# Chunk outputs of a decay recurrence: 64x64x64 products in two quarters of the array for block-diagonal 128x128x128 ones

## What was changed

For each chunk and each of the three terms there are now two products instead of one: head 0 with rows 0 to 63 and columns 0 to 63 of the tiles, into partitions 0 to 63 of bank 1, and head 1 with rows and columns 64 to 127, into partitions 64 to 127 of bank 2. Chunks are the outer loop, and both heads are finished in the last chunk. The output is then already in the layout [channel, token], so the two sums become two copies of 64 partitions by 512 elements.

```diff
-                    for g in range(2):
-                        for q in range(4):
-                            i = 4 * g + q
-                            pe.matmul(bank[1 + g][:, col(q)], st[:, i, :], kr[:, i, 1, :], start=True, stop=False)
-                            pe.matmul(bank[1 + g][:, col(q)], vt[:, i, :], ak[:, i, 1, :], start=False, stop=False)
-                            ins = pe.matmul(bank[1 + g][:, col(q)], us[:, i, :], an[:, i, 1, :], start=False, stop=True)
-                        ins.then_inc(S["ot"], 1)
+                    for i in range(NCH):
+                        for term in range(3):
+                            for g in range(2):
+                                r = slice(g * CR, (g + 1) * CR)
+                                lhs, rhs_ = ((st[r, i, r], kr[r, i, 1, r]), (vt[r, i, r], ak[r, i, 1, r]), (us[r, i, r], an[r, i, 1, r]))[term]
+                                ins = pe.matmul(bank[1 + g][r, i * CR:(i + 1) * CR], lhs, rhs_, start=term == 0, stop=term == 2)
+                                if i == NCH - 1 and term == 2:
+                                    ins.then_inc(S["ot"], 1)
                     W(pe, "o", 2)
                     pe.matmul(bank[6][:], self.con("ones64"), o, start=True, stop=True).then_inc(S["m1"], 1)
...
                     for g in range(2):
                         W(dve, "ot", g + 1)
-                        dve.tensor_reduce(o[:, g * 256:(g + 1) * 256].rearrange("p (c t) -> p c t", t=CR),
-                                          bank[1 + g][:].rearrange("p (c g t) -> p c t g", g=2, t=CR), AX, ALU.add).then_inc(S["o"], 1)
+                        dve.tensor_copy(o[g * CR:(g + 1) * CR, :], bank[1 + g][g * CR:(g + 1) * CR, :]).then_inc(S["o"], 1)
```

## The computation

```python
def rwkv7_scan(r, w, k, v, kk, b):
    def step(state, inp):
        r_t, w_t, k_t, v_t, kk_t, b_t = inp
        sa = jnp.einsum('bhvk,bhk->bhv', state, kk_t)
        state = (state * w_t[:, :, None, :] - sa[..., None] * b_t[:, :, None, :]
                 + v_t[..., None] * k_t[:, :, None, :])
        return state, jnp.einsum('bhvk,bhk->bhv', state, r_t)
...
    o = rwkv7_scan(r_h, w_h, k_h, v_h, kk, kk * a_h)
    mean = jnp.mean(o, axis=-1, keepdims=True)
    var = jnp.mean(jnp.square(o - mean), axis=-1, keepdims=True)
    o = ((o - mean) * lax.rsqrt(var + RWKV_GN_EPS)).reshape(bsz, T, D_A) * lnx_w + lnx_b
```

## Baseline

| | |
|---|---|
| time, median of 3 runs | 1664.06 us (1659.09 to 1664.29) |
| the profiled execution: span | 1660.7 us |
| the three runs one by one | 1664.29, 1659.09, 1664.06 us |
| TensorE busy | 1425.9 us, 86% of the span |
| TensorE weight loads | 884.3 us, 53% |
| VectorE busy | 571.7 us, 34% |
| ScalarE busy | 441.7 us, 27% |
| GpSimd busy | 108.3 us, 7% |

### One profiled run, no edit

The page is one execution under the profiler, slowest core; times in us unless marked ns, Lnnn a source line. Parts: engine busy times, 40 slices in busy tenths (PEclk is TensorE's granted clock), DMA queues, the critical chain, the costliest instruction groups (busy, mean ns, idle before and its releaser), DMA issues. The chain is left out here.

```text
span 1660.7 us, 16379 instructions
## 1 busy us (share of the span) xinstructions
PE 1425.9 (86%) x5969; PEld 884.3 (53%) x5969; DVE 571.7 (34%) x1020; ACT 441.7 (27%) x728; POOL 108.3 (7%) x158
## 2 busy tenths in 40 slices
PE   5997978979785999999998997699859999999960
PEld 3444747556474554857658566345534554554520
DVE  3237254261721005455364553222341211211117
ACT  4154343242331024424244153011201111111102
POOL 0000000000000001001010010000011122122110
PEclk9997989989885999999999998799959999999985
DMA  5100010000000201000010000460038998998907
GB/s 204 43 1 0 1 40 0 0 0 0 0 1 15 75 0 39 1 26 13 0 36 2 0 0 1 177 232 38 26 105 295 323 337 314 317 317 314 334 26 315
DMA packets 114247, 164.71 MB, mean 99 GB/s; under 512 B 12086, under 2 KB 97436, under 8 KB 108956
## 3 DMA queue, kind: packets, MB, share of 16 engines
q1 hardware_dynamic: 104988, 147.33, 25.5%
q0 software_dynamic: 9216, 16.80, 2.7%
HBM read 155.71 MB, written 25.17 MB: 109 GB/s over the span
## 5 line engine op out<-in xcount | busy, mean ns | idle before, releaser
L675 PE MATMUL bank<-hT_or_x,gdn_w 128*128 128x512 f32 x384 | 175.5, 594 | 2.1 <-ACT gdn_raw L574 2.1
L1377 PE MATMUL bank<-rt_w_out,mixT 128*128 128x512 f32 x256 | 114.4, 607 | 5.4 <-DMA rt_w_out<-w_out 5.4
L1672 PE MATMUL bank<-w_gate_up_early,ex_xt 128*128 128x512 f32 x256 | 115.7, 606 | 1.8 <-DVE ex_xt L1774 1.8
L1672 PE MATMUL bank<-mixT,ex_xt 128*128 128x512 f32 x256 | 112.5, 592 | 0.0
L675 PEld LDWEIGHTS bank<-hT_or_x,gdn_w 128*128 128x128 f32 x384 | 68.6, 191 | 68.1 <-issue 64.5
L1741 ACT ACTIVATE ex_xt<-bank 128x512 f32<-128x512 f32 x32 | 19.1, 597 | 291.6 <-PE bank L1666 291.6
L991 PE MATMUL bank<-hT_or_x,rwkv_w 128*128 (+1 forms) x192 | 91.0, 593 | 0.0
L1377 PEld LDWEIGHTS bank<-rt_w_out,mixT 128*128 128x128 f32 x256 | 49.3, 195 | 66.1 <-issue 59.2
L1672 PEld LDWEIGHTS bank<-w_gate_up_early,ex_xt 128*128 128x128 f32 x256 | 49.7, 195 | 64.4 <-issue 64.4
L1672 PEld LDWEIGHTS bank<-mixT,ex_xt 128*128 128x128 f32 x256 | 48.7, 190 | 61.2 <-issue 61.2
L1790 DVE COPY ex_hid_t<-bank 128x256 f32<-128x256 f32 x32 | 13.6, 424 | 186.7 <-PE bank L1677 186.7
(11 more groups left out here) (388 smaller groups left out, 2258.3 us busy)
## 6 DMA issues: line engine op xcount, KB each, us to landing
w_gate_up_early<-moe_w_gate SPq DMA_DIRECT2D x16, 1024.0 KB, 5.8
w_gate_up_early<-moe_w_up SPq DMA_DIRECT2D x16, 1024.0 KB, 10.3
w_down_early<-moe_w_down SPq DMA_DIRECT2D x16, 1024.0 KB, 12.2
mixT<-moe_w_gate SPq DMA_DIRECT2D x16, 1024.0 KB, 5.8
mixT<-moe_w_up SPq DMA_DIRECT2D x16, 1024.0 KB, 10.4
ex_w_down<-moe_w_down SPq DMA_DIRECT2D x16, 1024.0 KB, 12.2
fin_y<-expert_rows SPq DMA_DIRECT2D x8, 1024.0 KB, 12.9
gdn_w<-w_in SPq DMA_DIRECT2D x12, 512.0 KB, 3.6
```

The source lines that it names most:

```text
L675: ins = pe.matmul(self.bank[b0 + half][:], wqkv[:, m, kt, :], self.hT[:, kt, half * HALF:(half + 1) * HALF], start=kt == 0, stop=kt == KT - 1)
L1377: ins = pe.matmul(bank[2 * (i % 2) + half][:], self.mixT[:, kt, i * P:(i + 1) * P], wo[:, kt, half * HALF:(half + 1) * HALF], start=kt == ...
L1672: ins = pe.matmul(bank[gb][:], xt[:, b, kt, :], W[w][0][:, kt, :], start=kt == 0, stop=kt == KT - 1)
```

## Measured

The kernel needs nearly the same time, 0.39% less.

| | before | after |
|---|---|---|
| median | 1663.11 us (1659.09 to 1664.29, 6 runs) | 1656.89 us (1653.04 to 1658.77, 6 runs) |
| ratio | | 0.9961, 95% interval 0.9948 to 0.9975 |
| span of the profiled execution | 1660.7 us | 1655.3 us |
| TensorE busy | 1425.9 us | 1416.0 us |

A forecast was written before the change was run, and what follows sets the result against it. The exposed stretch between recurrence and head norm, with weight loads pacing its products, was taken to set the change: 1.4 us gained by partial overlap, 0.7 lost to copies, times four, -2.8 us, giving 1661 us, between 1652 and 1682.

The forecast's parts named there:

- within 0.3%: Whole kernel: time within 0.3% of before, chance 0.40; faster by more had 0.34, slower by more 0.26.
- the case of full overlap: Chunk products: both quarters run fully side by side, 2.8 us a body; (-2.7 + 0.7) x 4 = -8, 1656 us.
- Nothing hides the stretch between the recurrence and the head norm, and it counts four times: Last recurrence step to head norm: products, head sum and norm's first product run exposed, so one pass's change counts four times.
- A pass with half of the weight columns and half of the streamed ones costs half of 0.115 us: Chunk products on TensorE: weight load halves with its columns, about 0.057 us a pass, 5.5 us for 96 in a row.
- The strongest case for a slower kernel: Chunk products: 64-column weight load costs as much as 128; 96 passes take 11 us, +25 us in all, 1689 us.
- Part of the overlap between the quarters is likeliest, 4.1 us a body: Chunk products: the array's quarters run partly side by side, taking 4.1 us a body, 1.4 less than before.
- The second exposed copy costs 0.7 us a body: VectorE after the products: both copies wait for the last chunk, each 0.691 us, so 0.7 us more is exposed.
- The sum has no other term: Whole kernel: only the product gain and the exposed copy were summed, (-1.4 + 0.7) x 4 = -2.8 us.

## Looking back

### Why the forecast was right in direction but too small, and which step missed

The forecast was 1661 us, 2.8 less than before, with a range of 1652 to 1682 and "within 0.3%" as the likeliest class. Measured were 1656.9 us, 6.2 less than before: inside the range, but more than twice the forecast gain, and faster by 0.37 to 0.39%, just outside that class. What came is close to the case of full overlap that stood beside the forecast (8 us less, 1656 us).

**The main cause: the products of the two heads run side by side in the array.** A pass is one matmul of the two that an fp32 product takes. 96 half-size passes took 3.02 us in a body where 48 full ones had taken 5.52. With all products of one head ahead of those of the other, and nothing else changed in them, the same 96 passes took 5.63 us and the kernel 1679.9 us. So the smaller products by themselves bring nothing (5.63 against 5.52); the whole gain comes from their order, which alternates between two halves of the array's rows. At full clock a chunk takes 0.35 us, whether it is 12 passes of alternating heads or 6 of one head: the overlap is complete. Columns have no part in it: with both heads in the same 64 columns the products took 3.01 us and the kernel 1657.3 us. The heads also differed in their PSUM bank in all of these kernels. A new bank alone brings nothing: in the kernel before, the step from the last product in one bank to the first in the other took 0.23 us, and the next one 0.22. Whether two heads in one bank would overlap as well was not run. The Trainium skill, in "TensorE: Matmul & The Clock Gate", section "Why this matters for your kernels", says that small-K matmuls that lie in distinct row groups run at the same time; this trace agrees for fp32 products of 64 rows, 0.029 us a pass against 0.058 in turn, and 5.63/3.02 = 1.9 over the whole stretch.

**Step by step.**

- *Nothing hides the stretch between the recurrence and the head norm, and it counts four times.* Held: the norm's first product came 1.70 us sooner in each of three bodies and 1.97 in the fourth.
- *A pass with half of the weight columns and half of the streamed ones costs half of 0.115 us.* Held: 5.63/96 = 0.059 us when one quarter works alone. The strongest case for a slower kernel, that a weight load of 64 columns costs as much as one of 128 (1689 us), needed 11 us for the products and falls with it. Fewer streamed columns alone do not do it: in the kernel before, the router's passes with 36 streamed columns and full weights took 0.116 us. What the halved weights do alone, in rows or in columns, was not separated, since both halvings were in every run.
- *Part of the overlap between the quarters is likeliest, 4.1 us a body.* This is the step that missed. It was a middle between none (5.5) and full (2.8), with no row behind it. The overlap is full: eight chunks at 0.35 us are the 2.8 us, and the 0.2 more in the measured 3.02 us are the slower first chunk (0.40) and the length of the last pass. The term was 1.4 us of gain a body, and it is 2.5.
- *The second exposed copy costs 0.7 us a body.* Held: the norm's first product waits 1.49 us behind the last chunk product and not 0.78. In the kernel before, holding the first sum back until all products were done lengthened that wait from 0.78 to 1.38 us and cost 2.85 us in all; after the change, giving one of the copies to ScalarE brought the wait to 0.82 us and the kernel to 1653.9 us.
- *The sum has no other term.* Two are missing from it. The first small product starts 0.09 us later after a full-array one. The Trainium skill, in "TensorEngine Tiling (Array Packing)", section "Key Properties", says that a change of tiling mode drains the engine; no run here isolates that, but such a drain would fit within those 0.09 us. And the granted clock took part: in the profiled execution the score products behind the first body ran partly at half clock (mean 0.79 in the 10 us around them, 1.00 before the change), and 1.2 of the 1.7 us won in the first body were gone by their end. Behind the second body it was 1.0 us; behind the fourth the lead grew by 0.95.

With the right overlap the sum is (-2.5 + 0.7 + 0.1) x 4 = -6.8 us; the four bodies of the trace gained 7.1, the profiled spans differ by 5.4 and the medians by 6.2. The step from 7.1 to 5.4 can be followed in the profiled executions: 0.67 us because this one came to the first body's products later, 1.2 and 1.0 lost to the clock, 0.95 won by it, and 0.2 in the rest. What lies between the sum and the medians is within the scatter of single executions (1653 to 1659 us after the change); where that scatter comes from was not looked into.

### What to carry to other kernels

In this kernel a block-diagonal fp32 product could be cut into two small ones with a gain because neighbouring instructions lay in different rows of the array (and in different PSUM banks): order alone was worth 2.6 us in 5.6, and the small products in the wrong order gave nothing and lowered the clock besides. Count what the finer cut does to the operations behind it: here a copy lost its cover and took back 0.7 of 2.5 us, and a second, idle engine gave it back. Where two mechanisms bound a term, say which rows would place it between them, and give the full effect its own weight rather than take the middle.

### What the runs showed of the hardware that was not expected

- TensorE's granted clock came out lower when the same products ran one head at a time, although the engine showed no more idle time around them. With one quarter of the array at work at a time (busy 6.00 of 6.00 us, clock 1.00), a wait of 1.50 us for the copies behind it and then more products, 6 us that began 1 to 2 us behind the products had a mean of 0.72, in each of the first three bodies; with the heads alternating, and a wait of 1.49 us, they had 1.00. In the fourth body, where the clock was at its lower level (0.50, 1.2 GHz) to begin with, it stayed there through 10 us in which TensorE was busy for 10.00; with the heads alternating it rose within the first 4 us (mean 0.62). The order cost 23 us in the medians, where the longer products at full clock account for 4 x 2.6 = 10. What it is in the order that the clock follows, these runs do not show.
- The records of the single matmuls do not show the overlap: an fp32 64x64 matmul has a duration of 218 ns at the median in either order. Only the distance of the starts does (0.35 us for 12 passes with the heads alternating, for 6 in turn).
- A copy out of PSUM of 64 partitions by 512 elements takes as long on VectorE as one of 128 partitions (688 and 691 ns), 0.59 us on ScalarE, and the two engines read two banks at once without delay.
